# Gates of the first three expert steps from SBUF, and row fetches that begin three steps later

### What is the reference?

```python
def _peer_ffn(x, w_q, sub_keys, expert_u, expert_v):
    ...
    gate = jax.nn.softmax(best_s, axis=-1)
    ...
    def chunk(args):
        xc, ic, gc = args
        u = jnp.take(expert_u, ic, axis=0)
        act = jax.nn.gelu(jnp.einsum('cd,cjd->cj', xc, u), approximate=False) * gc
        return jnp.einsum('cj,cjd->cd', act, jnp.take(expert_v, ic, axis=0))
```

### Which lines change?

In the first three steps only 224 of the 352 gate columns are loaded from HBM, and VectorE takes the other 128 from `grid_last`. The queue of loads waits for the last store at the third step and not ahead of the first. The loads of x1 and the row fetches wait until three steps are gated. All uses of rows come 12 quarters (three steps) later.

```diff
+    EARLY_STEPS, LATE_USES, SPLIT = 3, 12, DENSE - P
...
         def uses_at(n):
 
-            return n // 16 * 10 + SLOTS.index(n % 16) if n % 16 in SLOTS and n < Q * STEPS else None
+            n -= LATE_USES
+            return n // 16 * 10 + SLOTS.index(n % 16) if n >= 0 and n % 16 in SLOTS and n < Q * STEPS else None
...
             def load_gate(s):
-                sp.dma_start(gt[s % 2][:, :], gate_d[block_of(s)]).then_inc(gt_in[s % 2], 16)
+                cols = SPLIT if s < EARLY_STEPS else DENSE
+                sp.dma_start(gt[s % 2][:, 0:cols], gate_d[block_of(s)][:, 0:cols]).then_inc(gt_in[s % 2], 16)
...
             for h in range(UR):
                 load_u(h)
-            sp.wait_ge(last_stored, 16)
-            sp.dma_start(x1[0][:, :], x1_d[0:P, :]).then_inc(x1_in, 16)
-            for f in range(FOLD):
-                sp.dma_start(x1[1][f * FEW:(f + 1) * FEW, :], x1_d[P:FETCH, :]).then_inc(x1_in, 16)
             load_gate(0)
             load_gate(1)
             load_u(3)
             for s in range(last):
+                if s == EARLY_STEPS - 1:
+                    sp.wait_ge(last_stored, 16)
                 if 2 <= s + 1 < STEPS:
                     sp.wait_ge(a_gated, s)
                     load_gate(s + 1)
+                if s == EARLY_STEPS - 1:
+                    sp.wait_ge(a_gated, EARLY_STEPS)
+                    sp.dma_start(x1[0][:, :], x1_d[0:P, :]).then_inc(x1_in, 16)
+                    for f in range(FOLD):
+                        sp.dma_start(x1[1][f * FEW:(f + 1) * FEW, :], x1_d[P:FETCH, :]).then_inc(x1_in, 16)
...
             def gate_hidden(s):
                 dve.wait_ge(gelu_done, s + 1)
                 dve.wait_ge(gt_in[s % 2], 16 * (s // 2 + 1))
-                dve.tensor_tensor(hid[:, :], hid[:, :], gt[s % 2][:, :], ALU.mult).then_inc(a_gated, 1)
+                if s < EARLY_STEPS:
+                    dve.tensor_tensor(hid[:, 0:SPLIT], hid[:, 0:SPLIT], gt[s % 2][:, 0:SPLIT], ALU.mult)
+                    dve.tensor_tensor(hid[:, SPLIT:DENSE], hid[:, SPLIT:DENSE], grid_last[:, block_of(s), :],
+                                      ALU.mult).then_inc(a_gated, 1)
+                else:
+                    dve.tensor_tensor(hid[:, :], hid[:, :], gt[s % 2][:, :], ALU.mult).then_inc(a_gated, 1)
...
                 dve.wait_ge(row_in[r % RR], 16 * (r // RR + 1))
+                if r == 0:
+                    dve.wait_ge(x1_in, 16 + 16 * FOLD)
...
             dve.wait_ge(cleared, 2)
-            dve.wait_ge(x1_in, 16 + 16 * FOLD)
...
             pool.wait_ge(last_stored, 16)
+            pool.wait_ge(a_gated, EARLY_STEPS)
```

More of the change, by code:

```diff
@@ L2119, in _, with experts @@
                 ins.then_inc(ones_made, 1)
-def experts(nc, x1_d, xs, gate_d, last_stored, fetch_idx, fetch_gates, expert_u, turned_d, raw_d, expert_v,
+def experts(nc, x1_d, xs, gate_d, grid_last, last_stored, fetch_idx, fetch_gates, expert_u, turned_d, raw_d, expert_v,
             yt, yt_last, y_fetch):
@@ L2581, in build @@
         y_fetch = [ctx.enter_context(nc.sbuf_tensor(f"y_{n}", [P, D], F32)) for n, _ in widths]
-        experts(nc, x1_d, xs, sums_d, last_stored, fetch_idx, fetch_gates, a["peer_u"], turned_d, raw_d,
+        experts(nc, x1_d, xs, sums_d, grid_last, last_stored, fetch_idx, fetch_gates, a["peer_u"], turned_d, raw_d,
                 a["peer_v"], yt, yt_last, y_fetch)
```

### Where does the old version spend its time?

How to read it: one execution, slowest core, us unless ns; L and a number is a source line. 1 busy time by engine, 2 the same in 40 slices (tenths; PEclk the granted TensorE clock), 3 DMA queues, 4 the chain that set the end, 5 groups by cost and what they waited for, 6 DMA issues and landing times. The chain is left out here.

```text
span 4823.6 us, 61902 instructions
## 1 busy us (share of the span) xinstructions
PE 4288.0 (89%) x23132; PEld 3815.9 (79%) x23132; DVE 3353.0 (70%) x5067; ACT 1553.5 (32%) x2737; POOL 660.7 (14%) x533
## 2 busy tenths in 40 slices
PE   8999997658888488969996499999999999999995
PEld 6888886235666477858775499999999999999995
DVE  4444443767992443549918588888888888899986
ACT  2121111333432232122226333333333333333332
POOL 0000000002431000013450011111111111111110
PEclk9999998767989799989999899999999999999997
DMA  9999998347535454965444899999999999999993
GB/s 282 310 318 310 312 313 249 120 141 156 154 109 156 141 180 150 295 202 161 142 170 119 267 317 313 320 318 317 318 315 321 318 315 320 316 313 314 313 316 122
DMA packets 588615, 1198.92 MB, mean 249 GB/s; under 512 B 69576, under 2 KB 333616, under 8 KB 531536
## 3 DMA queue, kind: packets, MB, share of 16 engines
q1 hardware_dynamic: 525248, 849.59, 57.1%
q0 software_dynamic: 46080, 335.56, 19.0%
q10 hardware_dynamic: 17040, 10.49, 0.8%
HBM read 1009.26 MB, written 228.15 MB: 257 GB/s over the span
## 5 line engine op out<-in xcount | busy, mean ns | idle before, releaser
L102 PE MATMUL h_ps<-xs,h_ut 128*128 128x352 f32 x6144 | 1084.2, 325 | 52.2 <-DVE h_ut L96 52.2
L102 PE MATMUL h_ps<-h_a,h_v 128*128 128x352 f32 x6144 | 1074.7, 324 | 8.2 <-DVE h_a L96 8.2
L102 PEld LDWEIGHTS h_ps<-xs,h_ut 128*128 128x128 f32 x6144 | 1015.0, 189 | 54.7 <-DVE h_ut L96 54.7
L102 PEld LDWEIGHTS h_ps<-h_a,h_v 128*128 128x128 f32 x6144 | 1005.0, 189 | 10.8 <-DVE h_a L96 10.8
L102 PE MATMUL a_ps<-xt_hi,a_w 128*128 128x512 f32 x2304 | 711.1, 390 | 7.8 <-DVE a_w L96 7.8
L102 PEld LDWEIGHTS a_ps<-xt_hi,a_w 128*128 128x128 f32 x2304 | 433.4, 188 | 98.3 <-issue 8.0
L102 PE MATMUL a_ps<-xt_lo,a_w 128*128 128x512 f32 x1152 | 448.9, 390 | 0.0
L96 DVE TENSOR_TENSOR h_v<-h_v_raw,h_v 128x512 fp32r<-128x512 f32 x512 | 350.5, 685 | 88.3 <-ACT h_v L95 87.9
L95 ACT ACTIVATE h_v<-h_v_raw 128x512 fp32r<-128x512 f32 x512 | 319.3, 624 | 261.7 <-PE h_ps L102 261.7
L96 DVE TENSOR_TENSOR h_ut<-h_u_raw,h_ut 128x512 fp32r<-128x512 f32 x352 | 241.9, 688 | 152.6 <-ACT h_ut L95 120.9
L96 DVE TENSOR_TENSOR a_w<-a_raw,a_w 128x2048 fp32r<-128x2048 f32 x72 | 163.4, 2272 | 197.5 <-ACT a_w L95 101.6
(11 more groups left out here) (341 smaller groups left out, 6409.0 us busy)
## 6 DMA issues: line engine op xcount, KB each, us to landing
h_v_raw<-in_peer_v SPq DMA_DIRECT2D x128, 1024.0 KB
h_u_raw<-turned_d SPq DMA_DIRECT2D x176, 512.0 KB
a_raw<-in_w_in SPq DMA_DIRECT2D x36, 2048.0 KB
a_xin<-in_peer_u SPq DMA_DIRECT2D x288, 256.0 KB, 7.4
turned_d<-a_xin SPq DMA_DIRECT2D x72, 1024.0 KB, 6.6
raw_d<-in_peer_u SPq DMA_DIRECT2D x320, 128.0 KB, 3.5
h_u_raw<-raw_d SPq DMA_DIRECT2D x80, 512.0 KB
yt_last<-sums_d SPq DMA_DIRECT2D x128, 176.0 KB, 4.0
```

Of the source, the lines that this page charges most:

```text
L102: mm = pe.matmul(out, lhs[a], rhs[b], start=(first and n == 0), stop=(last and n == 2))
```

### What were the times without the change?

| what | value |
| --- | --- |
| median of three runs | 4827.0 us |
| profiled execution, its own time | 4825.3 us |
| its span | 4823.6 us |
| TensorE busy | 4288.0 us, 89% of the span |
| VectorE busy | 3353.0 us, 70% |
| ScalarE busy | 1553.5 us, 32% |
| last store of the gate matrix issued | 2697.4 us |
| first row fetch issued | 2731.1 us |
| DMA engines from 2720 to 2730 us | busy share 1.16, 315 GB/s |
| TensorE in the same 10 us | 0.00 us busy |

### What was predicted before the run?

The prediction took TensorE to bound the expert loop. From 4827 us it took 42 us for the entry, added 74 us for the boundaries and 6 us for the last steps: 4865 us, range 4836 to 4888 us.

### What happened to the run time?

Change in run time: +2.0%.

The change made the kernel slower: 4919.12 us, the median of four runs (4911.55 to 4920.68), against 4824.01 us before (now four runs too, 4819.13 to 4827.09), a ratio of 1.0198 with a 95% interval of 1.0186 to 1.021. The profiled execution took 4911.55 us, with a span of 4909.8 us, which is 86.2 us longer than the span before. The 95 us between the medians are 9 us more than that, mostly because the other three runs took 4919 us or more. Their mean granted clock was 0.939 to 0.940, that of the profiled run 0.942; there is no trace of them to show where they lost the time.

What follows compares the result with a forecast made beforehand.

Steps and rivals of the forecast that it cites:

- The cost at the boundaries: At group boundaries in the loop, three row uses right before the gating cost 2.4 us at each of 31, 74 us.
- The entry: At the loop's start, steps 0 to 2 run beside the store of the last grid; gain 42 us, 30 to 48 plausible.
- Its first half: At the loop's start, steps 0 to 2 beside the store end near 2738 us instead of 2783 us.
- The 15 us: At the loop's start, after steps 0 to 2, x1, four rows and v still cost about 15 us before step 4.
- The end: In the last steps, seven row uses of 2.3 us each now fall there and add 6 us.
- The strongest way to the other side: Boundaries absorb the uses because VectorE enters them earlier; only the entry's gain less the tail remains, 4791 us; faster: 0.11.

### Why the direction was right and the size was not

The kernel became 95 us slower where about 38 us were forecast (4865 us, with 4836 to 4888 us as the range). The main cause of the measured outcome is the new place of the row uses, VectorE's operations on fetched rows of 2.3 us each. TensorE works in groups of four steps, which make 16 quarters of u and 16 of v. At the boundary of two groups it needs at once what VectorE makes of the step just ended: the gating (the multiplication by the gates) and the low half behind it. Twelve quarters later three uses fall into quarters 13, 14 and 15 of a group, ahead of that gating, and TensorE stands still there for 2.62 to 2.70 us, and 3.99 us at the last boundary: 31 times, 83.5 us in all against 4.0 us before. With that shift of the uses alone in the kernel before, the same 31 waits came and it took 4927.03 us; with the change kept and the uses at 16 quarters instead of 12, which restores their places, the waits were 4.2 us and the kernel took 4810.36 us.

**The cost at the boundaries was forecast by the right mechanism and came out larger.** The prediction took 2.4 us for each of 31 boundaries, 74 us, from a gating elsewhere in the group that already followed three uses. The waits measured about 2.65 us each and 79.5 us more than before, in all. The 31 groups lost 91.0 us, though, because a wait also costs after it ends: in four groups the granted clock fell behind the wait, to 0.72 over the next 6 us, which made each of them 1.5 us longer, and a group at full clock still lost 0.26 us beyond its wait. With one use in ten moved from just ahead of the gating to just behind it, the wait fell to 0.38 us, the 31 groups lost only 14.7 us, and the kernel took 4833.79 us.

**The entry was the step that failed.** The prediction put its gain at 42 us, as if x1 (the tokens that the rows are multiplied with), four rows and v would cost about 15 us ahead of step four. Its first half held: the gating of step two ended at 2735.6 us (forecast near 2738 us), and the first four steps ran in one piece beside the store of the last gate block. But the gain was 17.1 us. With the loads of those steps beside it the store landed 41.3 us after its issue and not 33.4 us, so what waits for it began at about 2739 us, 8 us later than before. Then x1, four rows, two v blocks, gates and three halves of u are issued within 6 us. These are some 9.8 MB (x1 2, rows 4, v 2, u 1.5, gates 0.3), and from 2739 to 2765 us the DMA engines moved 322 GB/s with a busy share of 0.99, at which rate 9.8 MB take about 30 us. Step four's u was there only at 2765.1 us, after 8.37 MB, and TensorE waited 25.12 us.

The 15 us were too few for the prediction's own list: x1, four rows and one v block are 7 MB, which would take 467 GB/s, and the fastest of the six windows of 10 us from 2740 to 2800 us in the kernel before shows 416. There 14 us lay between the first fetch (2731.1 us) and VectorE's restart (2744.67 us), but only x1 and the first row had to be in by then; v was first issued at 2770.65 us. With the loads of u put ahead of x1, u came 21 us earlier (2744.1 us) but v came at 2770.6 us, and TensorE got no further. A kernel whose rows come later than v and u wasn't run, so what the rows alone cost there isn't shown.

The Trainium skill, "DMA: Bandwidth & Descriptors", section "Issuing engines are not separate DMA queues", says that DMAs started by the scalar, sync or gpsimd engine run on the same 16 DMA engines and interleave. The trace agrees with it: the rows come from GpSimd's queue and the rest from SyncE's, and from 2739 to 2765 us they took 48.6% and 50.6% of the time of the same 16 engines, 322 GB/s together.

After that came the boundary effect that the prediction had charged to the 31 later boundaries and not to the first one: three uses ran between 2767.0 and 2778.6 us, and the first gating behind them let TensorE wait another 7.89 us. With the uses at 16 quarters that wait wasn't there, and the entry took 64.61 us instead of 73.75 us. So of the 25 us that the entry's gain fell short, 9 us go with this wait, and 16 us were lost without it.

**The end was sized at half.** Seven uses among the last quarters were forecast to cost 6 us and cost 12.4 us. VectorE was busy for 9.32 us of 10, and TensorE waited 7.0 us for additions. The other 5.4 us are v products that took longer, mostly where the granted clock was lower: 0.72 from 4800 to 4810 us, behind the 3.99 us wait with which that stretch begins, and 0.86 from 4830 to 4840 us. The prediction had counted the extra work alone, and its 6 us don't follow from its figures as they stand: it doesn't say over how many quarters the uses spread.

In sum, -17.1, +91.0 and +12.4 us make 86.2 us with the parts around the loop; forecast were -42, +74 and +6. The profiled execution took 4911.55 us and the other three about 4919 us or more; where their 8 us went isn't shown. The strongest way to the other side, that the boundary absorbs the uses and the kernel gets faster, didn't come true: all 31 boundaries waited.

### What carries over to other kernels?

A loop that interleaves several engines' work has a place in each period where one engine needs another at once, and shifting side work by a number that isn't a multiple of the period can move it into that place: 2.65 us a period here, cut to 0.4 us by moving one operation in ten by one slot. With a shift by the whole period of 16 quarters instead of 12, the same change made the kernel 15 us faster than before (4810.36 against 4825.04 us). Check a shift against the period first, by a stretch of the old trace where the same order already occurs. When loads are put off to free the start, add up all that is then issued together and divide by the measured rate, and ask which of them the next step needs last.

### What did the runs show of the hardware?

Waits of 2.65 us of TensorE, one in each 65 us, sometimes lowered its granted clock behind them (a mean of 0.72 over the next 6 us, between its two levels of 0.50 and 1.00) and sometimes not (1.00): in 4 groups of the changed kernel, 6 with the loads reordered and 10 with the late uses alone, which took 1.2 to 1.6 us longer each, and no group was that long where the waits were 0.4 us. Why one wait does it and the next doesn't isn't shown. In the timeline, twelve matmuls took 3.89 us behind the wait of 25.12 us (the lower of the two levels, 1.2 GHz: 0.50 from 2760 to 2770 us) and 2.10 us at full clock. The Trainium skill, "TensorE: Matmul & The Clock Gate", section "Part 1: The HAM clock gate", says that the throttled state is the default and activity releases it; the trace agrees, as a u quarter that took 3.72 us right behind the restart at 2780.16 us took 2.08 us again from 2786.73 us on.
